# A two-block transformer kernel: weight-panel splits on GpSimd, and the tail of the attention reordered

## The chip, the cores and the metric

The kernel runs on one core of one Trainium2 chip. The metric is the device time of one execution in microseconds (us); lower is better. The engines are TensorE (PE in the profile; PEld is its weight load), VectorE (DVE), ScalarE (ACT), GpSimd (POOL) and SyncE (SP, which here only issues DMAs). They run their own instruction streams and wait for one another through semaphores.

## The reference

One sequence of 512 tokens of width 1024 goes through two blocks, all in float32:

```python
x = x + 0.5 * swiglu(rms_norm(x, ffn1_norm), w_gate, w_up, w_down)          # ffn1
h = rms_norm(x, mix_norm); z = h @ w_in                                     # mixer
g_a, g_b, z_uv, z_q, z_k, z_v = split(z)
y_a = gmlp_chunk_mixer(z_uv, ...)
y_b = diff_attention(q, k, v, ..., b_subln, lam_init)                       # 8 heads, causal
m = sigmoid(g_a) * (y_a @ a_w_proj) + sigmoid(g_b) * (y_b @ b_w_proj)
x = x + m @ w_out
x = x + 0.5 * swiglu(rms_norm(x, ffn2_norm), ...)                           # ffn2
h = rms(x, norm1_w) * (1 + sc1) + sh1                                       # second block
x = x + g1 * (concat(rms(s5(...)), rms(sliding_window_attention(...))) @ w_out)
x = x + g2 * conv_ffn(rms(x, norm2_w) * (1 + sc2) + sh2, ...)               # ffn3
```

## The kernel before

**Products.** Every large product is done in three matmuls. A float32 operand is split in a rounded part (`_hi`, type fp32r) and the rest (`_lo`), and hi·hi, hi·lo and lo·hi are summed in a PSUM bank. Activations lie feature by feature: a tile is 128 features by 512 tokens. Eight tiles make up x or h. Weights come in panels of 128 x 2048 elements, numbered n over the whole kernel, through two buffers (n even and odd): SP loads `w_raw`, ScalarE rounds it to `w_hi` (L615), and VectorE subtracts to get `w_lo` (L1012). This subtraction is called the split of panel n. It counts up the semaphore `w_split`, for which PE waits before it uses the panel, and SP before it loads panel n+2. PE spends about 48 matmuls on a panel, or some more with fewer columns.

**Norms.** An RMS norm (n1 before ffn1, nm before the mixer, n2 before ffn2, p1 before the second mixer, p2 before ffn3) sums squares: GpSimd adds those of the first tiles (L531, L533), ScalarE those of the last two (L627), PE sums over the partitions into bank 7. Then ScalarE takes the root (L629) and rounds the stage's second panel (`panel`), VectorE refines the root in three steps (L1021 to L1023), and for each of eight tiles VectorE scales (L1028), ScalarE rounds to `h_hi` (L636, L638), and VectorE subtracts to get `h_lo` (L1036, L1038). PE starts the stage's first product tile by tile as these come. VectorE's loop splits the second panel of the stage behind the scaling of tile 5. GpSimd splits only panel 0 of the kernel (L518).

**Attention with work beside it.** The eight heads times four query blocks give 32 units u. For each, PE computes the scores of unit u+2 (L1881, L1883), transposes the weights of u (L1892), multiplies values for u-1 (L1616) and then issues `PER_UNIT` = 12 fill matmuls (L1857). The fill is one stream of 480 matmuls: eight tiles of g_a (24 each), eight of a_proj (12 each), eight of g_b (24 each), in turns in banks 4 and 5, so a tile may start when the tile two before it has been taken out of its bank. ScalarE takes out g_a and g_b with a sigmoid (L791), VectorE multiplies a_proj's into `ga` (L1339), both in `beside(u-1)` of the next unit, for the tiles that `beside_done` says have ended in a unit; VectorE's stands behind the two row maxima (L1348) of unit u+2.

**The tail.** Behind the last unit come 24 fill matmuls, meanwhile ScalarE takes the roots for the heads' norm (L831) and VectorE scales heads 0 and 1 (L1381). Then, for each head, PE transposes its four blocks (L1921) into bank 6 or 7 and issues 9 fill matmuls; VectorE multiplies by the gain (L1391), ScalarE rounds to `yb_hi` (L835), VectorE subtracts to `yb_lo` (L1398). When all eight heads and all fill are through, PE runs b_proj: panel 0 and panel 1 one after the other, each over all eight k (`by_k`, L1674), then the other two panels. b_proj's panels 0 and 1 are rounded when g_b's panels 2 and 3 are done.

## Time and profile before

| | |
|---|---|
| median of 3 runs | 1958.39 us (1957.97 to 1959.61) |
| profiled execution | 1957.97 us |
| its span | 1956.1 us |
| PE busy | 1874.0 us, 96% |
| DVE busy | 1122.3 us, 57% |
| ACT busy | 764.0 us, 39% |
| POOL busy | 249.3 us, 13% |
| chain that ended last | PE 87%, DVE 9%, ACT 2% |

The span is the time from the first to the last instruction of the profiled execution. A busy matmul's end is modelled, so neighbouring matmuls overlap in the rows: the time that one takes is the distance between two starts. The granted clock is TensorE's, as a share of 2.4 GHz; it has two levels, so 0.5 is the lower one, 1.2 GHz. In windows of the timeline an idle time in brackets stands before an instruction with what ended it.

### The profile page before, as it was taken

How to read it: one execution, taken by the hardware profiler on the slowest of the kernel's cores; microseconds unless marked ns; L12 is line 12 of the kernel's file. 1: busy time of each engine (PE TensorE's matmuls, PEld its weight loads, DVE VectorE, ACT ScalarE, POOL GpSimd, SP SyncE). 2: the span in 40 equal slices, each digit the busy share in tenths (PEclk: the TensorE clock that was granted, in tenths of full speed). 3: DMA queues.
4: the chain of work that ended last, by engine and by line, in shares of the span. 5: the costliest groups of instructions: out<-in, count | busy, mean ns of one | idle time of the engine just before them, and what ended most of it. 6: DMA issues, size and time to landing. Idle time of an engine off the chain costs nothing.

```text
span 1956.1 us, 22665 instructions
## 1 busy us (share of the span) xinstructions
PE 1874.0 (96%) x8169; PEld 1443.9 (74%) x8169; DVE 1122.3 (57%) x1447; ACT 764.0 (39%) x1077; POOL 249.3 (13%) x241
## 2 busy tenths in 40 slices
PE   8999999999999999999999999997787999999998
PEld 5888888878886778777888888684334768888887
DVE  6566336354555566548777333548998566556533
ACT  4222222243346866224444322333324354455422
POOL 2112001100000000031100000304674300000000
PEclk9999999999999999999999999999998999999999
DMA  6555313233221121235545222432110222223222
GB/s 203 194 172 183 117 60 105 94 115 106 87 86 65 44 65 65 87 107 179 186 141 170 86 86 91 129 108 75 54 54 11 86 65 93 100 86 95 74 88 86
DMA packets 161895, 200.57 MB, mean 103 GB/s; under 512 B 7104, under 2 KB 136490, under 8 KB 161834
## 3 DMA queue, kind: packets, MB, share of 16 engines
q1 hardware_dynamic: 148714, 163.02, 26.2%
q0 software_dynamic: 8672, 28.33, 4.4%
q10 hardware_dynamic: 4448, 8.41, 1.1%
q8 instruction: 37, 0.61, 0.1%
q14 instruction: 24, 0.20, 0.0%
HBM read 189.24 MB, written 10.50 MB: 102 GB/s over the span
## 4 chain that ended last, share of the span: by engine, by line
PE 87%; DVE 9%; ACT 2%; issue 2%; DMA 0%; POOL 0%; DVEq 0%; POOLq 0%; ACTq 0%
PE bank L1674 40%; PE bank L1641 34%; PE bank L1857 6%; DVE sc_a L1523 2%; PE bank L1616 2%; PE bank L1881 1%; DVE sc_v L1532 1%; PE bank L1653 1%; PE bank L1766 1%; DVE tmp L1544 1%; DVE sc_p L1544 1%; PE bank L2069 1%; DVE sc_p L1543 1%; DVE tmp L1028 1%; PE bank L1892 0%
## 5 line engine op out<-in xcount | busy, mean ns | idle before, releaser
L1012 DVE TENSOR_TENSOR w_lo<-w_raw,w_hi 128x2048 fp32r<-128x2048 f32 x157 | 369.7, 2355 | 466.3 <-ACT w_hi L615 466.1
L615 ACT CAST w_hi<-w_raw 128x2048 fp32r<-128x2048 f32 x158 | 301.3, 1907 | 757.7 <-PE bank L1674 367.5
L1674 PE MATMUL bank<-h_hi,w_hi 128*128 128x512 f32 x1120 | 448.7, 401 | 19.4 <-ACT h_hi L638 9.3
L1674 PE MATMUL bank<-h_hi,w_lo 128*128 128x512 f32 x1120 | 445.5, 398 | 0.0
L1674 PE MATMUL bank<-h_lo,w_hi 128*128 128x512 f32 x1120 | 355.3, 398 | 0.1
L1674 PEld LDWEIGHTS bank<-h_hi,w_hi 128*128 128x128 f32 x1120 | 212.6, 190 | 74.4 <-issue 22.8
L1674 PEld LDWEIGHTS bank<-h_lo,w_hi 128*128 128x128 f32 x1120 | 212.0, 189 | 52.1 <-DVE h_lo L1038 0.5
L1674 PEld LDWEIGHTS bank<-h_hi,w_lo 128*128 128x128 f32 x1120 | 212.7, 190 | 50.2 <-issue 0.2
L1641 PE MATMUL bank<-hid_hi,w_lo 128*128 128x512 f32 x528 | 208.8, 396 | 0.0
L1641 PE MATMUL bank<-hid_hi,w_hi 128*128 128x512 f32 x528 | 208.8, 396 | 0.0
L1641 PE MATMUL bank<-hid_lo,w_hi 128*128 128x512 f32 x528 | 208.8, 396 | 0.0
L531 POOL TENSOR_TENSOR tmp<-x 128x512 f32<-128x512 f32 x24 | 28.9, 1203 | 891.7 <-DVE x L1418 440.8
L1641 PEld LDWEIGHTS bank<-hid_hi,w_hi 128*128 128x128 f32 x528 | 99.2, 188 | 24.1
L1641 PEld LDWEIGHTS bank<-hid_hi,w_lo 128*128 128x128 f32 x528 | 99.2, 188 | 24.0
L1641 PEld LDWEIGHTS bank<-hid_lo,w_hi 128*128 128x128 f32 x528 | 99.2, 188 | 23.9
L1641 PE MATMUL bank<-w_hi,h_hi 128*128 128x512 f32 (+1 forms) x272 | 104.3, 383 | 0.0
L1641 PE MATMUL bank<-w_lo,h_hi 128*128 128x512 f32 (+1 forms) x272 | 103.8, 381 | 0.0
L1641 PE MATMUL bank<-w_hi,h_lo 128*128 128x512 f32 (+1 forms) x272 | 103.7, 381 | 0.0
L1616 PE MATMUL bank<-tmp,cT 128*128 128x512 f32 x96 | 59.9, 760 | 32.7 <-POOL tmp L592 20.9
L1101 DVE TENSOR_TENSOR tmp<-tmp,bank 128x512 f32<-128x512 f32 x44 | 28.4, 685 | 96.4 <-PE bank L1674 96.4
L1073 DVE SCALAR_TENSOR_TENSOR mod_acc<-mod_raw,small,mod_acc 128x512 f32<-128x512 f32 x84 | 63.2, 752 | 32.5 <-DMA mod_raw<-in_w_mod 30.2
L511 POOL DMA_DIRECT2D mod_raw<-in_w_mod x96 | 53.0, 552 | 214.0 <-DVE mod_acc L1070 157.9
(368 smaller groups left out, 2590.6 us busy)
## 6 DMA issues: line engine op xcount, KB each, us to landing
w_raw<-in_w_in SPq DMA_DIRECT2D x29, 1024.0 KB, 5.2
mod_raw<-in_w_mod POOLq DMA_DIRECT2D x96, 256.0 KB, 3.6
w_raw<-in_ffn_w_gate SPq DMA_DIRECT2D x22, 1024.0 KB, 6.8
w_raw<-in_ffn_w_up SPq DMA_DIRECT2D x22, 1024.0 KB, 5.4
w_raw<-in_w_up SPq DMA_DIRECT2D x22, 1024.0 KB, 5.1
w_raw<-in_ffn_w_down SPq DMA_DIRECT2D x16, 768.0 KB, 4.6
w_raw<-in_ffn_w_down SPq DMA_DIRECT2D x16, 640.0 KB, 4.3
w_raw<-in_w_out SPq DMA_DIRECT2D x8, 1024.0 KB, 5.1
```

The source lines that it names most:

```text
L511: pool.dma_start(mod_raw[:, k % MOD_SLOTS, :], wm[:, k, bass.ds(i * T + first * T, T)])\
L531: done(pool.tensor_tensor(tmp[:, min(k, 1), :], x[:, k, :], x[:, k, :], ALU.mult))
L615: act.copy(w_hi[i % 2][:], w_raw[i % 2][:]).then_inc(S("w_hi_done"), 1)
L1012: dve.tensor_tensor(w_lo[s][:], w_raw[s][:], w_hi[s][:].bitcast(F32), ALU.subtract).then_inc(S("w_split"), 1)
L1073: ins = dve.scalar_tensor_tensor(mod_acc[:], mod_raw[:, k % MOD_SLOTS, :], small[:, k:k + 1], mod_acc[:], ALU.mult, ALU.add)
L1101: dve.tensor_tensor(tmp[:, 2 + t, :], tmp[:, t, :], B[2 + t][:], ALU.mult).then_inc(S("hid"), 1)
L1523: dve.tensor_tensor(sc_a[:, i, :], a[:], r[:, w, :], ALU.mult).then_inc(S("scan_in"), 1)
L1544: dve.tensor_tensor(scan_product(st, 3), sc_v[:, 3, :], r[:, 0, :], ALU.mult).then_inc(S("scan_q"), 1)
L1616: mm = pe.matmul(out_ap, stationary, moving, start=first and i == 0, stop=last and i == len(terms) - 1)
L1641: mm = pe.matmul(out_ap, stationary, moving, start=first and i == 0, stop=last and i == total - 1)
L1674: mm = pe.matmul(bank[:], w[:, k, at], h[:, k, :], start=k == first and part == 0 and i == 0, stop=k == last and part == 1)
L1857: mm = pe.matmul(beside_bank(name, t)[:], stationary, moving, start=j == 0, stop=j == 3 * k - 1)
```

## The change

It has three edits.

1. The split of the stage's second panel in n1, nm, n2, p1 and p2 leaves VectorE's norm loop. GpSimd does it instead: in n1 behind panel 0's, in nm behind its loads of the gating parameters, in n2, p1 and p2 behind its additions for the norm.
2. `PER_UNIT` is 14 instead of 12. The tail gets the remaining 32 fill matmuls at once, before the first transpose, and none between the heads.
3. In the tail, the transposes go to banks 4 to 7, and b_proj's first two panels are computed head by head between them: panel 0 two heads behind the transposes, panel 1 five. The transposes of heads 0 and 1 wait for g_b's last two tiles to be out of banks 4 and 5. The tile `yb_lo` moves to the place of `h_lo`, and `m_lo` to the former place of `yb_lo`; VectorE waits for the end of g_b before its head loop.

```diff
-        PER_UNIT = 12
-        FIRST_TAIL, PER_HEAD = 24, 9
+        PER_UNIT = 14
...
             split(0)
+            split(1)
...
+            split(BASE["mixer"] + 1)
             pool.wait_ge(S("ws_landed"), 16)
...
             norm("n2", "mixer")
+            split(BASE["ffn2"] + 1)
...
             norm("p1", "ffn2")
+            split(BASE["mix2"] + 1)
...
             norm("p2", "mix2")
+            split(BASE["ffn3"] + 1)
...
-                    if k == 5 and panel is not None:
-                        split(panel)
...
             beside(len(UNITS))
+            dve.wait_ge(S("pe_done"), used(PART["g_b"][0] + 3))
             for h in range(HEADS + 1):
...
-                if h:
-                    beside(len(UNITS) + h)
...
             values(len(UNITS) - 1)
-            beside(FIRST_TAIL)
-
-            for h in range(HEADS):
-                pe.wait_ge(S("o_scaled"), h + 1)
-                if h >= 2:
-                    pe.wait_ge(S("yb_h"), h - 1)
-                for b in range(TB):
-                    mm = pe.transpose(B[6 + h % 2][:, b * P:(b + 1) * P], o_of(h)[:, b, :], ident[:])
-                mm.then_inc(S("yb_t"), 1)
-                beside(PER_HEAD)
+            beside(480 - PER_UNIT * len(UNITS))
 
             n = PART["b_proj"][0]
-            for i in range(2):
-                pe.wait_ge(S("w_split"), n + i + 1)
-                by_k(n + i, [B[2 * i], B[2 * i + 1]], yb_hi, yb_lo, (lambda k: pe.wait_ge(S("yb_split"), k + 1)) if i == 0 else None)
+            lag = 3
+            for h in range(HEADS + 2 + lag):
+                if h < HEADS:
+                    pe.wait_ge(S("o_scaled"), h + 1)
+                    if h < 2:
+                        pe.wait_ge(S("g_b_out"), 7 + h)
+                    if h >= 4:
+                        pe.wait_ge(S("yb_h"), h - 3)
+                    for b in range(TB):
+                        mm = pe.transpose(B[4 + h % 4][:, b * P:(b + 1) * P], o_of(h)[:, b, :], ident[:])
+                    mm.then_inc(S("yb_t"), 1)
+
+                for i in range(2):
+                    if 0 <= h - 2 - lag * i < HEADS:
+                        pe.wait_ge(S("w_split"), n + i + 1)
+                        by_k(n + i, [B[2 * i], B[2 * i + 1]], yb_hi, yb_lo, lambda k: pe.wait_ge(S("yb_split"), k + 1), (h - 2 - lag * i,))
```

Three places show how instructions move. The first is TensorE in the tail, before: one head's transposes of `qT` (which holds the head's output there), its 9 fill matmuls and the next head's transposes.

```order
L1921 MATMUL bank<-ident,qT 128x128 [waits yb_h,o_scaled]
L1921 MATMUL bank<-ident,qT 128x128 x3
L1857 MATMUL bank<-h_hi,w_hi 128x512
L1857 MATMUL bank<-h_lo,w_hi 128x512
L1857 MATMUL bank<-h_hi,w_lo 128x512
L1857 MATMUL bank<-h_hi,w_hi 128x512 [waits g_b_out]
L1857 MATMUL bank<-h_lo,w_hi 128x512
L1857 MATMUL bank<-h_hi,w_lo 128x512
L1857 MATMUL bank<-h_hi,w_hi 128x512
L1857 MATMUL bank<-h_lo,w_hi 128x512
L1857 MATMUL bank<-h_hi,w_lo 128x512
L1921 MATMUL bank<-ident,qT 128x128 [waits yb_h,o_scaled]
```

After the change, TensorE from the last fill matmul on:

```order
L1854 MATMUL bank<-h_hi,w_lo 128x512
L1923 MATMUL bank<-ident,qT 128x128 [waits g_b_out,o_scaled]
L1923 MATMUL bank<-ident,qT 128x128 x3
L1923 MATMUL bank<-ident,qT 128x128 [waits g_b_out,o_scaled]
L1923 MATMUL bank<-ident,qT 128x128 x3
L1923 MATMUL bank<-ident,qT 128x128 [waits o_scaled]
L1923 MATMUL bank<-ident,qT 128x128 x3
L1671 MATMUL bank<-yb_hi,w_hi 128x512 [waits yb_split,w_split]
L1671 MATMUL bank<-yb_hi,w_lo 128x512
L1671 MATMUL bank<-yb_hi,w_hi 128x512
L1671 MATMUL bank<-yb_hi,w_lo 128x512
L1671 MATMUL bank<-yb_lo,w_hi 128x512 x2
```

The fill is gone from between the transposes; three heads' transposes stand in a row, and the first product of b_proj behind them waits for the first `yb_lo` (`yb_split`).

The second is VectorE at the same place, before, from the split of b_proj's first panel on (`stat` gets the roots' reciprocals, the `qT` lines scale a head):

```order
L1012 TENSOR_TENSOR w_lo<-w_raw,w_hi 128x2048 [waits w_split,w_hi_done]
L1376 RECIPROCAL stat<-stat 128x32 [waits at_root]
L1381 TENSOR_TENSOR qT<-qT,stat 128x512 [waits dve_done]
L1381 TENSOR_TENSOR qT<-qT,stat 128x512
L1391 TENSOR_SCALAR tmp<-bank,vec 128x512 [waits yb_t]
L1381 TENSOR_TENSOR qT<-qT,stat 128x512
L1391 TENSOR_SCALAR tmp<-bank,vec 128x512 [waits yb_t]
L1381 TENSOR_TENSOR qT<-qT,stat 128x512
L1398 TENSOR_TENSOR yb_lo<-tmp,yb_hi 128x512 [waits yb_hi_out]
```

And after the change:

```order
L1012 TENSOR_TENSOR w_lo<-w_raw,w_hi 128x2048 [waits w_split,w_hi_done]
L1374 RECIPROCAL stat<-stat 128x32 [waits at_root]
L1379 TENSOR_TENSOR qT<-qT,stat 128x512 [waits dve_done]
L1379 TENSOR_TENSOR qT<-qT,stat 128x512
L1012 TENSOR_TENSOR w_lo<-w_raw,w_hi 128x2048 [waits w_split,w_hi_done]
L1390 TENSOR_SCALAR tmp<-bank,vec 128x512 [waits yb_t,pe_done]
L1379 TENSOR_TENSOR qT<-qT,stat 128x512
L1390 TENSOR_SCALAR tmp<-bank,vec 128x512 [waits yb_t]
L1379 TENSOR_TENSOR qT<-qT,stat 128x512
L1395 TENSOR_TENSOR yb_lo<-tmp,yb_hi 128x512 [waits yb_hi_out]
```

The split of b_proj's second panel now stands ahead of the first head's gain; before it stood within the head loop, behind the gains of the first four heads.

The third is TensorE where tile 4 of a_proj starts (operands `ya_hi`, `ya_lo`), before: it is the first fill matmul of a unit.

```order
L1892 MATMUL bank<-ident,tmp 128x128 [waits at_t_out,at_a]
L1616 MATMUL bank<-vtok,aT 128x128 [waits at_o,at_t_out]
L1616 MATMUL bank<-vtok,aT 128x128 x3
L1857 MATMUL bank<-ya_hi,w_hi 128x512 [waits a_proj_out,w_split]
L1857 MATMUL bank<-ya_lo,w_hi 128x512
```

After the change:

```order
L1889 MATMUL bank<-ident,tmp 128x128 [waits at_t_out,at_a]
L1889 MATMUL bank<-ident,tmp 128x128
L1613 MATMUL bank<-vtok,aT 128x128 [waits at_o,at_t_out]
L1854 MATMUL bank<-ya_lo,w_hi 128x512
L1854 MATMUL bank<-ya_hi,w_lo 128x512
L1854 MATMUL bank<-ya_hi,w_hi 128x512 [waits a_proj_out,w_split]
L1854 MATMUL bank<-ya_lo,w_hi 128x512
```

It now is the third fill matmul of a unit, and waits there for the product of tile 2 (`a_proj_out`).

## Rows read from the trace of the kernel before

**Rows 1.** What TensorE waited for (releaser: total us, times, longest).
```profile
PE bank L1674 <- ACT h_hi L638: 9.3, 2, 4.8
PE bank L1674 <- ACT h_hi L636: 8.9, 2, 4.6
...
PE bank L1766 <- ACT h_hi L636: 4.6, 1, 4.6
```

**Rows 2.** Windows, TensorE: us, busy (instructions), granted clock, DMA share, GB/s.
```profile
24.00:32.00 8.00, 7.77 (x27) 0.79 0.65 234
409.00:417.00 8.00, 7.31 (x25) 0.79 0.11 23
878.00:886.00 8.00, 7.17 (x21) 0.62 0.08 29
1263.00:1271.00 8.00, 7.61 (x27) 0.79 0.75 188
1574.00:1582.00 8.00, 7.70 (x21) 0.60 0.01 2
620.00:745.00 125.00, 125.00 (x692) 1.00 0.17 56
```

**Rows 3.** Timeline of norm n2: start us, us, instruction [idle before, releaser].
```profile
874.97 1.89 ACT L615 CAST w_hi<-w_raw 128x2048 fp32r<-128x2048 f32 x1
...
876.55 0.69 DVE L1023 SCALAR_TENSOR_TENSOR rstd<-tmp,rstd 128x512 f32<-128x512 f32 x1
877.28 1.42 DVE L1028 SCALAR_TENSOR_TENSOR tmp<-x,vec,rstd 128x512 f32<-128x512 f32 x2
...
878.83 0.77 PE L1674 MATMUL bank<-h_hi,w_hi 128*128 128x512 f32 x1 [4.58 <-ACT h_hi L636]
```

**Rows 4.** Timeline, GpSimd's one panel split.
```profile
14.54 4.52 POOL L518 TENSOR_TENSOR w_lo<-w_raw,w_hi 128x2048 fp32r<-128x2048 f32 x1 [11.15 <-ACT w_hi L615]
```

**Rows 5.** Timeline, VectorE and GpSimd where they meet in ffn1's down.
```profile
342.97 2.41 DVE L1012 TENSOR_TENSOR w_lo<-w_raw,w_hi 128x2048 fp32r<-128x2048 f32 x1 [1.30 <-ACT w_hi L615]
...
343.31 3.21 POOL L533 TENSOR_TENSOR tmp<-tmp 128x512 f32<-128x512 f32 x1
...
373.73 1.29 POOL L533 TENSOR_TENSOR tmp<-tmp 128x512 f32<-128x512 f32 x1
...
373.77 3.41 DVE L1012 TENSOR_TENSOR w_lo<-w_raw,w_hi 128x2048 fp32r<-128x2048 f32 x1 [1.30 <-ACT w_hi L615]
```

**Rows 6.** Timeline, attention units of 512 and 128 keys: values, product into ga.
```profile
688.24 0.39 PE L1616 MATMUL bank<-vtok,aT 128*128 128x128 f32 x2
...
689.37 0.68 DVE L1339 TENSOR_TENSOR ga<-ga,bank 128x512 f32<-128x512 f32 x1
...
692.23 0.61 PE L1616 MATMUL bank<-vtok,aT 128*128 128x128 f32 x4
...
692.45 0.68 DVE L1339 TENSOR_TENSOR ga<-ga,bank 128x512 f32<-128x512 f32 x1
```

**Rows 7.** Timeline, TensorE at the first transposes of the tail.
```profile
760.64 0.60 PE L1921 MATMUL bank<-ident,qT 128*128 128x128 f32 x4
...
761.31 0.40 PE L1857 MATMUL bank<-h_lo,w_hi 128*128 128x512 f32 x1
761.55 0.39 PE L1857 MATMUL bank<-h_hi,w_lo 128*128 128x512 f32 x1
```

**Rows 8.** Timeline of the tail, ScalarE and VectorE.
```profile
754.40 1.90 ACT L615 CAST w_hi<-w_raw 128x2048 fp32r<-128x2048 f32 x1 [2.15 <-PE bank L1857]
...
756.34 2.29 DVE L1012 TENSOR_TENSOR w_lo<-w_raw,w_hi 128x2048 fp32r<-128x2048 f32 x1 [7.77 <-ACT w_hi L615]
...
759.45 1.29 DVE L1381 TENSOR_TENSOR qT<-qT,stat 128x512 f32<-128x512 f32 x2
...
761.28 0.75 DVE L1391 TENSOR_SCALAR tmp<-bank,vec 128x512 f32<-128x512 f32 x1 [0.54 <-PE bank L1921]
761.95 0.68 DVE L1381 TENSOR_TENSOR qT<-qT,stat 128x512 f32<-128x512 f32 x1
```

More of the change, by code:

```diff
@@ L197, in overlay @@
             return made
-        h_hi, h_lo, rot, sc_a, sc_v, sc_p = overlay(
+        h_hi, h_lo, yb_lo, rot, sc_a, sc_v, sc_p = overlay(
             2 * KD,
             (0, "h_hi", [P, KD, T], F32R), (KD, "h_lo", [P, KD, T], F32R),
+            (KD, "yb_lo", [P, KD, T], F32R),
             (0, "rot", [P, ROT_SLOTS, 2, T], F32), (2 * ROT_SLOTS, "sc_a", [P, 4, T], F32),
@@ L222, in build @@
         )
-        vg, u_g, ya_hi, ya_lo, qT, kT, vtok, ga, gb, aT, m_hi, m_lo, yb_hi, yb_lo, ln_g, ln_b, wsT, ws_in, bs, qk_raw0, qk_raw1 = overlay(
+        vg, u_g, ya_hi, ya_lo, qT, kT, vtok, ga, gb, aT, m_hi, m_lo, yb_hi, ln_g, ln_b, wsT, ws_in, bs, qk_raw0, qk_raw1 = overlay(
             2 * KF,
@@ L230, in build @@
             (4, "gb", [P, KD, T], F32), (0, "aT", [P, 2, T], F32),
-            (12, "m_hi", [P, KD, T], F32R), (36, "m_lo", [P, KD, T], F32R), (20, "yb_hi", [P, KD, T], F32R), (28, "yb_lo", [P, KD, T], F32R),
+            (12, "m_hi", [P, KD, T], F32R), (28, "m_lo", [P, KD, T], F32R), (20, "yb_hi", [P, KD, T], F32R),
             (12, "ln_g", [P, A_W], F32), (13, "ln_b", [P, A_W], F32),
@@ L340, in build @@
         BESIDE_UNITS = [(name, t, terms) for name, terms in (("g_a", 3 * KD), ("a_proj", 3 * 4), ("g_b", 3 * KD)) for t in range(8)]
-        PER_UNIT = 12
-        FIRST_TAIL, PER_HEAD = 24, 9
+        PER_UNIT = 14
         def beside_done(u):
-            def issued(v):
-                units = min(v, len(UNITS))
-                return PER_UNIT * units + (FIRST_TAIL if v > units else 0) + PER_HEAD * max(v - units - 1, 0)
             at, made = 0, []
@@ L352, in beside_done @@
                 at += terms
-                if issued(u) < at <= issued(u + 1):
+                if PER_UNIT * u < at <= PER_UNIT * (u + 1) or (u == len(UNITS) and at > PER_UNIT * u):
                     made.append((name, t))
@@ L835, in _ @@
                 act.copy(yb_hi[:, h, :], tmp[:, h % 4, :]).then_inc(S("yb_hi_out"), 1)
-                beside(len(UNITS) + 1 + h)
             def parts(name, evacuate=None):
@@ L1012, in split, with norm @@
                 dve.tensor_tensor(w_lo[s][:], w_raw[s][:], w_hi[s][:].bitcast(F32), ALU.subtract).then_inc(S("w_split"), 1)
-            def norm(name, tiles, gain, shift=None, hi=None, lo=None, width=D, panel=None):
+            def norm(name, tiles, gain, shift=None, hi=None, lo=None, width=D):
                 hi, lo = (h_hi, h_lo) if hi is None else (hi, lo)
@@ L1146, in _ @@
             dve.tensor_copy(band[:], B[1][0:NQ, 0:BAND]).then_inc(S("band_made"), 1)
-            norm("n1", x, lambda k: col("ffn1_norm", k), panel=1)
+            norm("n1", x, lambda k: col("ffn1_norm", k))
             def exp(out, v, n):
@@ L1252, in _ @@
                                          lambda: None, lambda: None, lambda: None, lambda: None, s5_eigenvalue, s5_factors))
-            norm("nm", x, lambda k: col("mix_norm", k), panel=BASE["mixer"] + 1)
+            norm("nm", x, lambda k: col("mix_norm", k))
             def part_splits(name):
@@ L1390, in _ @@
                     dve.wait_ge(S("yb_t"), h + 1)
-                    dve.tensor_scalar(tmp[:, h % 4, :], B[6 + h % 2][:], col("b_subln", 0), 1.0 - LAM_INIT, ALU.mult, ALU.mult).then_inc(S("yb_h"), 1)
+                    dve.tensor_scalar(tmp[:, h % 4, :], B[4 + h % 4][:], col("b_subln", 0), 1.0 - LAM_INIT, ALU.mult, ALU.mult).then_inc(S("yb_h"), 1)
                 if h + 2 < HEADS:
                     scale(h + 2)
-                if h:
-                    beside(len(UNITS) + h)
                 if h:
@@ L1420, in _ @@
                     split(n + i + 2)
-            norm("n2", x, lambda k: col("ffn2_norm", k), panel=BASE["ffn2"] + 1)
+            norm("n2", x, lambda k: col("ffn2_norm", k))
             swiglu("ffn2")
@@ L1430, in _ @@
                 done(dve.scalar_tensor_tensor(gain2[:, i, :], mod[:, at:at + 8], 1.0, cols(name), ALU.add, ALU.mult))
-            norm("p1", x, lambda k: gain2[:, 0, k:k + 1], lambda k: mod[:, k:k + 1], panel=BASE["mix2"] + 1)
+            norm("p1", x, lambda k: gain2[:, 0, k:k + 1], lambda k: mod[:, k:k + 1])
             n, panels, _ = PART["u2"]
@@ L1584, in _ @@
                     split(n + i + 2)
-            norm("p2", x, lambda k: gain2[:, 1, k:k + 1], lambda k: mod[:, 24 + k:25 + k], panel=BASE["ffn3"] + 1)
+            norm("p2", x, lambda k: gain2[:, 1, k:k + 1], lambda k: mod[:, 24 + k:25 + k])
             base = BASE["ffn3"]
```

## The prediction

> **What bounds the kernel now.** I read the list of what TensorE (PE) waited for first. Nearly all its waits between matmul stages are five single ones, one at the head of each RMS norm (two in the first row, two in the second, one in the third), 4.3 to 4.8 us each [rows 1]; no later tile of a norm appears there. So PE sets the end, and in a norm it is held by a chain ACT, VectorE (DVE), ACT, until the first tile of h is there. Then the busy time by windows: over 125 us of the attention loop PE has no idle time at a granted clock of 1.00, while in the 8 us behind each norm's wait the clock is 0.60 to 0.79 [rows 2]: PE runs part of them at 1.2 GHz instead of 2.4. The third view is the timeline of the norm n2 [rows 3]: ACT's rounding of the second weight panel begins right behind the root and ends at 876.86; DVE updates rstd from 876.55 to 877.24 and makes the first tile from 877.28, and PE starts at 878.83.
>
> Edits 1 to 3 below are the panel splits moved to GpSimd (POOL), the attention loop with 14 fill matmuls per unit, and the tail behind it.
>
> **Edit 1, five splits from DVE to POOL.** Removed from DVE: one split, 2.29 us where it runs undisturbed [rows 8], behind the sixth tile of each of n1, nm, n2, p1, p2. PE lists no wait there [rows 1], so what DVE saves lies beside PE's work: 0. Added on POOL: the same subtraction, 4.52 us in the one instance that exists [rows 4]. It can start when ACT's rounding is done, 876.86 in n2, so 0.4 us before DVE asks for its first tile at 877.28, while DVE is still in the rstd update [rows 3]. What follows rests on rows of two engines that meet: a POOL addition from 373.73 and a DVE split from 373.77 overlap; the split reports 3.41 instead of 2.29 us, ending 2.16 us after POOL's end at 375.02. The other way round, DVE begins at 342.97 and POOL's addition at 343.31 takes 3.21 instead of 1.29 us [rows 5]. So two such instructions, both reading two SBUF operands, go one after the other, and the one that asked first goes first. In n2, POOL asks at about 876.95, gets its turn at 877.24 when the rstd update ends, and holds it until 877.24 + 4.52 - 0.15 = 881.6 (0.15 is start-up that overlaps the waiting, 1.29 against 3.21 - 2.07 = 1.14 in [rows 5]). DVE's first tile then ends at 881.6 + 0.69 - 0.13 = 882.2 instead of 878.0: 4.2 us later, and ACT's rounding and PE's start with it. The other four norms have the same chain at the same spacing (in n1 POOL falls one DVE instruction earlier, before the rstd update, with the same price). 5 x 4.2 = 21.0 us. Bounds: no row shows a hold longer than 1.3 us. If POOL gave way in pieces of that length, DVE's one waiting instruction would lose 1.2 us, 5 x 1.2 = 6; above, 4.6 each, 23. I take 21.0, because both pairs show waiting to the end of the instruction.
> The Trainium skill (SBUF — State Buffer, "Who interferes with whom") says that a DVE instruction with two SBUF inputs and a GpSimd instruction that reads SBUF exclude each other for the whole instruction, and that issue order decides who blocks. By it the term is 21.0 and rival (a) falls away. The trace agrees for holds of 1.3 us, 3.41 against 2.29 us [rows 5]; no row shows one of 4.5.
>
> Queued behind POOL's new waits: in n1 the band store and four mod_raw loads, about 5 us later, in n2 an iota, a cast and the loads, in p1 the loads of the S5 matrices and two memsets, about 7 us later, used by DVE only after both u2 panels, over 20 us on. The chain itself has moved by 4.2 us, so I count nothing for these. In nm the masking of ws_in stays behind the split as it stood behind the loads.
> The clock after a longer wait: PE already restarts at the low level in all five. A window of 8 us at mean clock c costs 8 x (1 - c): 1.7, 1.7, 3.0, 1.7, 3.2 us [rows 2]. I leave these as they are; had all five the cheapest or the dearest, it would be -3 or +5 us.
>
> **Edit 2, 14 fill matmuls per unit instead of 12.** The total stays at 480, and PE is without idle time in the loop [rows 2], so the loop's extra 64 matmuls are taken from the tail: 0 by themselves. But the tiles of a_proj, 12 matmuls each, no longer end with a unit. PE may start tile t only after DVE has multiplied tile t-2 out of its bank, which DVE does one unit later, behind the two row maxima of that unit. With 14 per unit, a_proj begins at matmul 192, so its tile 4 starts at matmul 240, position 2 of unit 17, and needs tile 2 (ended in unit 16); tile 5 starts at position 0 of unit 18. In a unit of the same key count as 17, PE's values start at 688.24 and the fill about 0.15 us later; position 2 is two matmuls of 0.233 us on (the spacing of two fill matmuls, 761.31 to 761.55, [rows 7]), 688.9; DVE's multiplication is from 689.37 to 690.05: PE waits 1.2 us. For one like unit 18 the fill would start at about 692.6, DVE's multiplication ends at 693.13: 0.6 us [rows 6]. Sum 1.8 us. Below, 0, if DVE has time in hand; above, 3, if tiles 2, 3 and 6, which come out within 0.3 us, wait as well.
>
> **Edit 3, the tail.** Before, each head's four transposes are followed by 9 fill matmuls, 2.1 us, which cover DVE's and ACT's chain; the transposes cost PE 761.31 - 760.64 - 0.233 = 0.43 us (761.31 is the second fill matmul) [rows 7], and from here to b_proj PE does not wait. After, all fill is gone before the transposes, and b_proj's own products are the cover; its first product needs the first yb_lo. Counted from E, the end of the last fill matmul: ACT rounds the second b_proj panel, and DVE splits it 1.94 us after that begins (754.40 to 756.34) [rows 8], E+2.0; this split now stands ahead of the head loop on DVE. DVE's first scaled tile starts 2.2 us on, E+4.2. Then 0.67 (tile to scale, 761.28 to 761.95), 0.6 (scale to the next, 1.29 for two of 0.69, [rows 8]), 0.67, 0.6, and yb_lo of 0.69: E+7.4, PE starts at E+7.5. Its own work would let it start at E - 0.17 + 3 x 0.43 = E+1.1. New wait: 6.4 us. Then DVE's head period, 0.67 + 0.6 + 0.6 = 1.87, against PE's 6 x 0.233 + 0.43 = 1.83 for three heads: with jitter 0.3 us; from the fourth step on PE has 12 matmuls and leads. After such a pause PE restarts at the low clock: 1.7 to 3.2 us by [rows 2], part under DVE's period: 2.0. Together 8.7; bounds 6 (the wait alone) and 10.5. The next panel: its split is ready four DVE instructions of 0.69 and 2.29 us, 5.0 us, after panel 0's products end, PE still has 24 x 0.233 = 5.6 us of panel 1: no wait. The moved tiles yb_lo and m_lo change addresses, not sizes, and DVE's wait for g_b's end is past by then: 0.
>
> **The sum.** 21.0 + 1.8 + 8.7 = 31.5 us. The profiled execution took 1957.97 us (span 1956.1, 1.9 around it), 0.4 under the median of the runs; so 1957.97 + 31.5 = 1989.5 us.
>
> **Rivals.**
> (a) The sharing gives way in pieces: edit 1 costs 6 instead of 21: 1974.5 us. For it: no long hold is on record. Against: both pairs in [rows 5] wait to the end. 0.07.
> (b) POOL never meets the chain, since DVE is first and its instructions follow within 0.04 us: edit 1 costs 0, 10.5 remain: 1968.5. Against: POOL's 343.31 got in as soon as the one DVE instruction ended. 0.04.
> (c) The tail is covered, because DVE's scaling and the panel's rounding run earlier than I have it: only 22.8 us, 1980.8. Against: the last fill matmul frees the panel's buffer, so nothing of that chain can start before E. 0.04.
> (d) Faster: DVE's five removed splits are what PE waits for, and the tiles behind the sixth come 2.2 us sooner each: 5 x 2.2 = 11 us off, if neither the sharing nor the tail costs anything: 1947.0. It decides only if PE stood behind the sixth tile, of which [rows 1] shows nothing. 0.02.
> (e) More than one DVE instruction per norm is held (the cast of rot_t, the mask of ws_in, p1's loads then late), and every restart is at the dearest clock: 1997 and more. 0.03.
> The forecast has 0.80, own range 1981 to 1997.
>
> **Range and chances.** The likeliest case gives 1989.5. Downwards (c) and part of the spread of edit 1 belong in, (a) and (b) mostly stay out with 0.13 together with (d); upwards the bounds 23, 3, 10.5 and 3 of clock give 1997.5. Range 1977 to 1998. A measurement of this kernel can tell about 0.2%, 4 us. All cases but (d) lie above that, unless (b) and (c) come together, for which I set aside 0.01: faster 0.02, same 0.01, slower 0.97.
>
> **What would show it.** Edit 1: in each norm one DVE instruction of 128x512 reporting about 5 us beside a POOL split of 4.5, and PE's first wait 8.5 to 9 us instead of 4.3 to 4.8; wrong, if those waits stay. Edit 2: two short waits of PE for DVE's product into ga, in the units of 512 and 128 keys of the a_proj stretch. Edit 3: three gaps of PE around the first transposes, 6 us in sum, the last ended by yb_lo, and slow matmuls after it. If POOL's split reports 8 us instead and DVE none, POOL was the one that waited, and (a) or (b) holds.

## The result, and the profile after

The changed kernel takes 1989.97 us (median of 4 runs, 1988.44 to 1991.02); the kernel before takes 1958.45 (1957.97 to 1959.61) beside it. The ratio is 1.0161, interval 1.0148 to 1.0173: 31.5 us slower. The forecast was 1989.5. Below, its terms are held against the trace one at a time, because a sum can be right with parts that are not; here it partly is so.

The profiled execution took 1990.19 us (span 1988.5, granted clock 0.978; before 1957.97, 1956.1 and 0.985). PE's busy time hardly moved (1876.0 us, before 1874.0), so the loss is idle time. The list of what PE waited for, in the kernel after (releaser: total us, times, longest), answers [rows 1]:

```profile
PE bank L1671 <- ACT h_hi L639: 17.6, 2, 8.9
PE bank L1671 <- ACT h_hi L637: 17.1, 2, 8.7
...
PE bank L1763 <- ACT h_hi L637: 8.7, 1, 8.7
...
PE bank L1923 <- DVE qT L1379: 2.4, 1, 2.4
PE bank L1923 <- ACT gb L792: 2.2, 1, 2.2
...
PE bank L1854 <- DVE ga L1337: 1.4, 2, 1.1
PE bank L1889 <- DVE tmp L1361: 1.1, 1, 1.1
PE bank L1671 <- DVE yb_lo L1395: 1.0, 2, 0.8
...
PE bank L1671 <- DVE w_lo L1012: 0.7, 1, 0.7
```

The first three rows are the five norm waits. They sum to 43.4 us, against 22.8 in [rows 1]: 20.6 us of longer waits for edit 1. The rest, but for the last row, are new and belong to edits 2 and 3: in the attention loop 2.5 us (ga and tmp), in the tail 5.6 us (gb, qT, yb_lo). Norm n2 in the timeline of the kernel after (start us, us, instruction, in brackets the idle time before and its releaser) answers [rows 3]:

```profile
899.52 0.69 DVE L1023 SCALAR_TENSOR_TENSOR rstd<-tmp,rstd 128x512 f32<-128x512 f32 x1
900.25 5.53 DVE L1028 SCALAR_TENSOR_TENSOR tmp<-x,vec,rstd 128x512 f32<-128x512 f32 x2
...
899.90 4.67 POOL L514 TENSOR_TENSOR w_lo<-w_raw,w_hi 128x2048 fp32r<-128x2048 f32 x1 [13.18 <-ACT w_hi L616]
...
905.91 0.76 PE L1671 MATMUL bank<-h_hi,w_hi 128*128 128x512 f32 x1 [8.68 <-ACT h_hi L637]
```

POOL asks at 899.90, while DVE updates rstd. DVE's two normalisations then report 5.53 us from 900.25 instead of 1.42, so 4.11 us more, and PE waits 8.68 instead of 4.58. DVE is held; POOL's row shows no stretch of several microseconds (4.67 against 4.52 in [rows 4]).

The clock behind the five waits and in the attention loop, in windows of the kernel after (PE only, columns as in [rows 2]):

```profile
29.00:37.00 8.00, 7.98 (x23) 0.62 0.69 250
420.00:428.00 8.00, 8.00 (x27) 0.74 0.37 123
906.00:914.00 8.00, 8.00 (x29) 0.82 0.73 258
1293.00:1301.00 8.00, 8.00 (x25) 0.69 1.01 223
1608.00:1616.00 8.00, 8.00 (x28) 0.75 0.34 119
635.00:760.00 125.00, 122.43 (x664) 1.00 0.18 60
```

The five still show both clock levels mixed, 0.62 to 0.82 against 0.60 to 0.79 in [rows 2], in another order; 8 x (1 - c) sums to 11.0 us against 11.3. The windows start between 0.8 us ahead of and 0.5 us behind the first matmul, so this is only a rough comparison. The loop, fully busy before, now has 2.57 us of idle time.

Where the time went can be read by stages, from the end of one of PE's waits to the end of the next (us, each from the profiled execution). The columns E1 to E3 are the first three experiments.

| stage | before | after | E1 | E2 | E3 |
|---|---|---|---|---|---|
| start to n1 | 24.23 | 29.02 | 28.96 | 24.24 | 24.79 |
| n1 to nm | 385.46 | 390.88 | 390.86 | 386.02 | 386.40 |
| nm to attention | 196.32 | 196.72 | 196.71 | 196.31 | 196.82 |
| attention to w_out (m_lo) | 224.81 | 237.17 | 225.02 | 237.25 | 233.92 |
| w_out to n2 | 48.01 | 52.12 | 52.12 | 48.00 | 48.01 |
| n2 to p1 | 384.56 | 386.96 | 387.16 | 386.11 | 386.03 |
| p1 to p2 | 310.91 | 314.62 | 313.77 | 311.01 | 310.99 |
| p2 to the end | 381.80 | 381.01 | 380.60 | 380.66 | 380.74 |

A stage that no edit touches can still differ by 1 to 1.5 us from one profile to the next, as the last row shows: E2 and E3 leave p2 and all behind it as before, and take 1.1 us less. The sections on E7 and on the hardware say where two such differences come from. So a stage's difference of this size shows an effect of an edit only where a wait or a clock stands beside it.

### The profile page after: what moved, and what is told of

Its sections match the earlier page's. It is cut to its first block, busy times and chain, and to the rows that moved or that the text cites. A ratio compares the mean times of both kernels' runs of the same rounds, so it can differ in the third digit from the quotient of the medians.

```text
span 1988.5 us, 22680 instructions
## 1 busy us (share of the span) xinstructions
PE 1876.0 (94%) x8169; PEld 1445.1 (73%) x8169; DVE 1132.6 (57%) x1442; ACT 770.1 (39%) x1081; POOL 273.7 (14%) x246
## 4 chain that ended last, share of the span: by engine, by line
PE 85%; DVE 10%; ACT 2%; issue 2%; DMA 0%; POOL 0%; DVEq 0%; POOLq 0%; ACTq 0%
PE bank L1671 40%; PE bank L1638 33%; PE bank L1854 6%; DVE sc_a L1520 2%; PE bank L1613 1%; DVE tmp L1028 1%; PE bank L1878 1%; DVE sc_v L1529 1%; PE bank L1650 1%; PE bank L1763 1%; DVE tmp L1541 1%; DVE sc_p L1541 1%; PE bank L2070 1%; DVE sc_p L1540 1%; ACT w_hi L616 0%
## 5 line engine op out<-in xcount | busy, mean ns | idle before, releaser
L1012 DVE TENSOR_TENSOR w_lo<-w_raw,w_hi 128x2048 fp32r<-128x2048 f32 x152 | 359.1, 2362 | 472.5 <-ACT w_hi L616 472.3
L1613 PE MATMUL bank<-tmp,cT 128*128 128x512 f32 x96 | 57.2, 729 | 33.4 <-POOL tmp L592 23.3
```

The source lines that it names most:

```text
L1012: dve.tensor_tensor(w_lo[s][:], w_raw[s][:], w_hi[s][:].bitcast(F32), ALU.subtract).then_inc(S("w_split"), 1)
L1613: mm = pe.matmul(out_ap, stationary, moving, start=first and i == 0, stop=last and i == len(terms) - 1)
```

## The experiments

Twelve kernels ran. Times are medians; "before" is the kernel before, run beside them: 1958.76 us with E1, E2, E5 and E4, 1959.98 with E3, E6, E7 and E8, 1960.15 with E11, E9 and E10, 1959.32 with E12. The rivals: the loss sits in the move of the split itself rather than in its meeting with the norm; the loss is mostly in the tail; the lower clock after a wait is a price of its own.

### E1: edit 1 alone

```diff
+            split(BASE["ffn2"] + 1)
...
-            norm("n2", x, lambda k: col("ffn2_norm", k), panel=BASE["ffn2"] + 1)
+            norm("n2", x, lambda k: col("ffn2_norm", k))
```

The first line is GpSimd's, the other two are VectorE's; the same at n1, nm, p1 and p2.

> The kernel before with the first edit alone: the five splits of the second weight panel behind the norms n1, nm, n2, p1, p2 go from DVE to POOL; attention's tail is as before. Theory H (POOL's 4.7 us subtract, started ahead of DVE's normalising, holds DVE for its whole length, and TensorE's wait for the first h_hi grows from 4.3-4.75 to 8.5-8.9 us five times): +21 us (20 to 22.5), 1979.5 us, and all five long waits in the trace. Rival T (most of the loss is in the tail, the five longer waits are partly given back by the missing DVE split): +8 or less. Rival C (the restart's lower clock adds to it): over +24.

Measured 1977.95 us: +19.2 us, ratio 1.0096 (1.0079 to 1.0113). All five waits stand as in the kernel after (8.46, 8.69, 8.69, 8.86, 8.70 us). That is 20.6 us more wait, a little above what the runs lost. In the stage behind n2 the wait for w_lo (1.24 us before) is gone: n2 to p1 grew 2.6, not 4.1 us. So theory H holds, with a small gain from the missing DVE split that the forecast had set to nothing. The wait for w_lo is the only part of that gain that a row names.

### E2: edits 2 and 3 alone

The diff is that of the change without edit 1.

> The kernel before with the second and third edits alone: 14 instead of 12 fill matmuls a unit and the head transposes interleaved with the b_proj products; all splits after norms stay on DVE. Additivity: what after lost over the first edit, +10.5 by the forecast's terms and +12.4 by the stretch from the attention's start to the wait for m_lo in the profile of after: 1969 to 1971 us. Rival (the edits interact: part of the 12.4 came from POOL's splits): +8.7 or less, 1967. The new waits (L1923 <- gb, L1923 <- qT, L1854 <- ga, L1889 <- tmp) should all stand here as they do in after.

Measured 1971.94 us: +13.2 us, ratio 1.0068 (1.0051 to 1.0085). Every new wait is there: 1.09 and 0.34 for ga, 1.15 for tmp, 2.19 for gb, 2.37 for qT, 0.84 for yb_lo. The stage attention to w_out is 237.25 us, as in the kernel after (237.17). 19.2 + 13.2 = 32.4 against 31.5 in the whole: the edits add up within what the runs can tell.

### E3: as E2, with 12 fill matmuls a unit

```diff
-        PER_UNIT = 14
+        PER_UNIT = 12
```

> As the run with the second and third edits alone, but with 12 fill matmuls a unit again, so the 96 that are left of the 480 run between the last unit and the first head transposes. The difference to that run (1971.9) is edit 2 as it acts in attention: the waits for ga (1.09 and 0.34) and for tmp (1.15) should vanish. Theory of separate terms: 2 to 3 us less than 1971.9, 1969.5 (1968.5 to 1970.5). Rival (edit 2 also makes the tail's wait: with 96 matmuls ahead of the transposes DVE's chain of scales and gb is ready, and the waits of 2.19 for gb and 2.37 for qT go too): 1965 or less. Rival (the fill matmuls cost the same wherever they stand and the waits of edit 2 were covered later): 1972.

Measured 1969.33 us, 2.6 us less than E2 (ratio to before 1.0047, 1.0030 to 1.0064); each against the kernel before of its own runs, +9.4 and +13.2, the difference is 3.8. The waits for ga and tmp are gone, 1.09 + 0.34 + 1.15 = 2.58 us, and the stage is 3.3 us shorter (233.92 against 237.25). The waits of the tail stand unmoved in the timeline of E3, though 96 fill matmuls now run ahead of the first transposes:

```profile
782.43 0.63 PE L1920 MATMUL bank<-ident,qT 128*128 128x128 f32 x4 [2.19 <-ACT gb L787]
785.43 1.12 PE L1920 MATMUL bank<-ident,qT 128*128 128x128 f32 x4 [2.37 <-DVE qT L1376]
787.38 0.77 PE L1668 MATMUL bank<-yb_hi,w_hi 128*128 128x512 f32 x1 [0.83 <-DVE yb_lo L1392]
```

So fill placed in front does not cover the tail: its chain starts at the end of the last fill matmul, however many there are. The two terms are separate, and edit 3 alone costs 224.81 to 233.92, 9.1 us, in its stage.

### E4: edit 1 with POOL starting late

```diff
             norm("n2", "mixer")
+            pool.wait_ge(S("norm_split"), NORM["n2"] + KD)
+            split(BASE["ffn2"] + 1)
```

The same at nm, p1 and p2; n1's split stays on DVE.

> The first edit for nm, n2, p1 and p2 alone (n1's split stays on DVE), and POOL waits until DVE has split all eight tiles of the norm before it starts. Theory H (the loss is the meeting of POOL's split with DVE's normalising, not the move): the four waits for h_hi are back at 4.3 to 4.8 us, and the time is +1 us (-1 to +4), 1959.5. Rival W (POOL delivers the low half of the second panel too slowly, or DVE is held at its next work just as long): +10 or more, with a wait for w_lo of some us behind each norm. Rival G (taking a 2.2 us subtract off DVE inside the norm gains): -2 or lower.

Measured 1970.08 us, +11.3 us: my +1 was wrong, although the first waits are back at 4.58, 4.57, 4.75 and 4.59 us. The stage from n2 to p1 takes 9.05 us more than before, the p1 to p2 stage 1.1 and that behind nm 0.9. PE's and POOL's rows of E4 behind n2:

```profile
912.69 0.36 PE L1702 MATMUL bank<-ones_r,mod_hi 128*128 128x2 f32 x1 [6.35 <-DVE mod_lo L1086]
...
890.22 4.60 POOL L518 TENSOR_TENSOR w_lo<-w_raw,w_hi 128x2048 fp32r<-128x2048 f32 x1 [24.10 <-DVE h_lo L1044]
894.76 0.55 POOL L503 IOTA rot_ti<- 128x512 int32 x1
895.38 0.61 POOL L504 CAST rot_t<-rot_ti 128x512 f32<-128x512 int32 x1
896.18 1.32 POOL L511 DMA_DIRECT2D mod_raw<-in_w_mod  x2 [0.19 <-issue]
```

POOL stood 24.10 us waiting for the norm, and behind that wait stood its loads of mod_raw. They now start at 896.18, 15.0 us behind PE's first matmul of n2 (881.19); in the kernel before they start at 873.90, 4.9 us ahead of it (878.83). PE meets the first mod step before its data are made, and waits 6.35 us. The expectation had counted what POOL's wait protects and not what queues behind it. E8 takes n2 out.

### E8: E4 without n2

```diff
-            pool.wait_ge(S("norm_split"), NORM["n2"] + KD)
-            split(BASE["ffn2"] + 1)
...
+            norm("n2", x, lambda k: col("ffn2_norm", k), panel=BASE["ffn2"] + 1)
```

> The late form of the first edit (POOL starts its split once DVE has split all eight tiles of the norm) at nm, p1 and p2 only; n1 and n2 keep their split on DVE. Reading of the late form's trace: 9 of its 11 us lie behind n2, where POOL's loads for mod_raw stand in its queue behind the delayed split and TensorE then waits 6.35 us for mod_lo; the three other places cost 0.7 to 1.2 us each. Theory Q (queue behind the wait): 1960.5 (1959 to 1962). Rival L (the late split holds DVE in its next work just as long, wherever it stands): 1966 or more. Rival N (a DVE without that split gains): 1958 or less.

Measured 1962.47 us, +2.5 us, ratio 1.0012 (1.0002 to 1.0022). 8.8 of E4's 11.3 us have gone with n2, as theory Q has it. E8 takes the late split and the late loads at n2 away together; that the loads were the cause rests on E4's rows, no run moves them alone. Where the split on POOL runs behind the norm's eight tiles, it holds nothing that PE waits for; what is left are waits for its w_lo, 0.79 us at nm and 1.21 at p1. It also gains nothing.

### E5: edit 1 with POOL's split in four pieces

```diff
-                pool.tensor_tensor(w_lo[s][:], w_raw[s][:], w_hi[s][:].bitcast(F32), ALU.subtract).then_inc(S("w_split"), 1)
+                for q in range(4):
+                    own = slice(q * T, (q + 1) * T)
+                    ins = pool.tensor_tensor(w_lo[s][:, own], w_raw[s][:, own], w_hi[s][:, own].bitcast(F32), ALU.subtract)
+                ins.then_inc(S("w_split"), 1)
```

> The first edit alone, with each of POOL's splits cut into four instructions of 512 columns (all of POOL's weight splits are cut so). Theory H1 (DVE is held out for the length of one POOL instruction): DVE gets in between the pieces, the first wait grows by about one piece, 1.1 to 1.5 us, instead of 4.2: +9 us (6 to 11), 1967. Rival H2 (the two engines share a rate over the whole split, whatever its instructions): +19 to +22 as with one instruction, 1979. Rival H3 (POOL queues its pieces back to back and DVE never gets in): also +21, but with the DVE instruction held 4.9 us in the trace.

Measured 1969.89 us, +11.1 us (ratio 1.0055, 1.0038 to 1.0072), against +19.2 for one instruction. POOL and DVE in the timeline of E5 at n2:

```profile
883.84 6.47 POOL L520 TENSOR_TENSOR w_lo<-w_raw,w_hi 128x512 fp32r<-128x512 f32 x4 [13.17 <-ACT w_hi L623]
...
884.19 3.30 DVE L1036 SCALAR_TENSOR_TENSOR tmp<-x,vec,rstd 128x512 f32<-128x512 f32 x2
887.41 1.76 DVE L1044 TENSOR_TENSOR h_lo<-tmp,h_hi 128x512 fp32r<-128x512 f32 x1
889.10 1.76 DVE L1036 SCALAR_TENSOR_TENSOR tmp<-x,vec,rstd 128x512 f32<-128x512 f32 x1
890.78 0.68 DVE L1044 TENSOR_TENSOR h_lo<-tmp,h_hi 128x512 fp32r<-128x512 f32 x1
```

The four pieces take 6.47 us instead of 4.67: they take turns with DVE's instructions, each of which reports about 1.0 us more (1.76 against 0.68 for h_lo) as long as pieces are left, and 0.68 again from 890.78. The hold is that of one instruction. It comes out at +11 and not +9, at the edge of the range of H1. The first wait grows by 0.88 at four of the norms and by 1.83 at n1, and four times PE also waits 0.5 to 0.6 us for the first h_lo: 7.4 us in all. The missing 3.7 us are in no wait. The granted clock has a share in them: in the 8 us from the first matmul of n1 and of n2 it is 0.50 in E5, so TensorE stays at the lower level throughout, against 0.80 and 0.67 before, and n1 to nm grows by 3.66 us where the waits in it grow by 1.5.

### E11: edit 1 with DVE going first

```diff
+            pool.wait_ge(S("norm_h"), NORM["n2"] + 1)
             split(BASE["ffn2"] + 1)
```

The same at all five norms.

> The first edit alone, with POOL waiting for DVE's first normalised tile before it starts its split, at all five norms: DVE has asked first. Theory H (whoever starts first holds the other out for one whole instruction; DVE has no lead of 4 us anywhere in a norm): TensorE's five first waits are back at 4.3 to 4.8 us, and a new wait for the first h_lo stands behind each, about 4.2 us less the 1.3 us that TensorE had in hand, 2.9 us; together +14 us (11 to 17) over the kernel before, 1973. Rival F (the hold matters only ahead of the first tile, afterwards TensorE's matmuls cover it): +5 or less, 1964. Rival S (the split slows DVE wherever it runs, so the loss is as before): +19, 1978.

Measured 1976.27 us, +16.1 us (ratio 1.0085, 1.0070 to 1.0101). PE, POOL and DVE in the timeline of E11 at n2:

```profile
887.49 4.96 POOL L518 TENSOR_TENSOR w_lo<-w_raw,w_hi 128x2048 fp32r<-128x2048 f32 x1 [14.35 <-DVE tmp L1038]
...
888.10 4.90 DVE L1046 TENSOR_TENSOR h_lo<-tmp,h_hi 128x512 fp32r<-128x512 f32 x1
...
888.21 0.77 PE L1684 MATMUL bank<-h_hi,w_hi 128*128 128x512 f32 x1 [4.58 <-ACT h_hi L646]
...
893.05 1.22 PE L1684 MATMUL bank<-h_lo,w_hi 128*128 128x512 f32 x2 [2.80 <-DVE h_lo L1046]
```

PE's first wait is back at 4.58 us. POOL now gets its turn behind DVE's first two tiles, and h_lo, which asks next, reports 4.90 us instead of 0.68. The wait for it is 2.7 to 2.8 us at four norms (1.11 at nm), where 2.9 had been expected. POOL's 4.96 here counts the time until DVE's running instruction was over. The five waits sum to 12.1 us, and 16.1 were lost. The clock goes with the rest: in the 8 us from the first matmul it is 0.50 or 0.51 at all five norms (0.62 to 0.81 before), where a second wait now begins 2 us behind the end of the first. The window of n2 in E11:

```profile
888.21:896.21 8.00, 5.20 (x12) 0.50 0.30 93
```

E5 and E11 move nothing but the length or the place of POOL's instructions, at all five norms, and the loss goes from 19 to 11 and 16. E8 puts three of the five behind the norm's tiles and leaves the other two on DVE, and loses 2.5. It is the meeting, and the instruction is its unit. How much of the loss in E5 and E11 is clock was not measured by a run.

### E6: DVE's split of the b_proj panel moved into the head loop

```diff
             scale(1)
-            beside(len(UNITS))
...
                     scale(h + 2)
+                if h == 3:
+                    beside(len(UNITS))
```

> As the run with the second and third edits alone, with DVE's one weight split that stands ahead of the head loop moved behind head 3 in that loop. Theory (TensorE's waits for gb and qT at the first transposes are DVE's backlog, of which the split is 2.2 us): 2 us less, 1970 (1969 to 1971), with the wait for qT down to about 0.2. Rival (that wait is bound by ACT's evacuation into gb and not by DVE): no change, 1972. Rival (the split now comes too late for the b_proj panel or holds up the heads): slower than 1973.

Measured 1971.56 us, 0.4 under E2: nothing that can be told apart. PE's rows of E6:

```profile
785.76 1.06 PE L1921 MATMUL bank<-ident,qT 128*128 128x128 f32 x8 [2.19 <-ACT gb L787]
788.52 0.76 PE L1669 MATMUL bank<-yb_hi,w_hi 128*128 128x512 f32 x1 [1.70 <-DVE yb_lo L1393]
...
796.24 0.47 PE L1669 MATMUL bank<-yb_hi,w_hi 128*128 128x512 f32 x1 [2.50 <-DVE yb_lo L1393]
```

The wait for qT did vanish, so the split was in that chain, but its 2.28 us came back behind head 3, as 2.50 us for yb_lo. The theory had the chain right and the spare room wrong: DVE has no 2.3 us in hand in the loop either. The last rival had said so; the price was the same, not a higher one. The wait for gb didn't move. In the kernel after it is ACT's: the rounding of the panel stands ahead of it and can't begin before the last fill matmul has left the panel's buffer, as ACT's and DVE's rows of the kernel after show:

```profile
791.73 1.90 ACT L616 CAST w_hi<-w_raw 128x2048 fp32r<-128x2048 f32 x1 [3.28 <-PE bank L1854]
793.53 0.59 ACT L792 ACTIVATE gb<-bank 128x512 f32<-128x512 f32 x1
...
793.66 2.29 DVE L1012 TENSOR_TENSOR w_lo<-w_raw,w_hi 128x2048 fp32r<-128x2048 f32 x1 [5.40 <-ACT w_hi L616]
795.87 0.74 DVE L1390 TENSOR_SCALAR tmp<-bank,vec 128x512 f32<-128x512 f32 x1
```

### E9: E3 with PE kept busy in the tail's waits

```diff
+            def busy(count):
+                for _ in range(count):
+                    pe.matmul(B[7][:], h_hi[:, 0, 0:P], h_hi[:, 0, :], start=True, stop=True)
...
+                busy({1: 8, 2: 9}.get(h, 0))
...
+                busy(3 if h == 2 else 0)
```

So 8 matmuls stand ahead of head 1's transposes, 9 ahead of head 2's, and 3 ahead of the first b_proj product.

> As the run of the second and third edits with 12 fill matmuls a unit (1969.3 us, attention to m_lo 9.1 us longer than before, of which 5.6 us are listed waits), with 8, 9 and 3 matmuls of 128x512 added in TensorE's waits for gb, qT and the first yb_lo; they write a bank that is free there, no result changes. Theory (about 2.5 us of the 9.1 are matmuls at the lower clock behind those waits, at 0.50 and 0.75): 2 us less, 1967.3 (1966.3 to 1968.3), granted clock 1.00 there. Rival (DVE's chain of 1.9 us a head sets the pace there, and faster matmuls only wait for yb_lo): no change, 1969.3, with more waits for yb_lo. Rival (the filler overruns): slower, 1970.5 or more.

Measured 1966.25 us, 3.1 under E3. The windows of the 8 us in the middle of the tail, first of E3, then of E9 (PE only):

```profile
784.00:792.00 8.00, 5.74 (x19) 0.57 0.41 131
```

```profile
784.00:792.00 8.00, 6.82 (x35) 1.00 0.40 131
```

The clock is full, and attention to w_out takes 232.20 instead of 233.92 us: 1.7 us is what the lower clock cost there (the forecast had 2.0). The first b_proj product starts where it did, 179.4 us into the stage in both, so all of it is gained behind the waits. The other 1.5 us of the difference lie in n2 to p1 (384.53 against 386.03), where the code is the same; the last section names them.

### E7, E10, E12: PE kept busy in the norms' waits

These start from the kernel before and ask what the clock after a wait is worth.

```diff
+            def keep_busy(n, count=16):
+
+                pe.wait_ge(S("w_split"), n + 1)
+                w = w_hi[n % 2]
+                for _ in range(count):
+                    pe.matmul(B[5][:], w[:, 0:P], w[:, 0:T], start=True, stop=True)
...
             norm("n2")
+            keep_busy(BASE["ffn2"])
```

E7 has it at all five norms, E10 at n1, nm and p2, E12 at all but n2.

> The kernel before, with 16 matmuls of 128x512 added in each of the five waits of 4.3 to 4.8 us for the first h_hi; they go into a bank that nobody reads, so no result changes. Theory (a long wait also costs afterwards: in the 8 us behind each of the five the granted clock was 0.65 to 0.84, which is 1.3 to 2.8 us each): with TensorE busy the clock stays near 1 there and the time falls by 8 to 11 us less what the filler overruns its wait, 1949 (1947 to 1953). Rival (the granted clock falls for work that is done as well, or the filler overruns and gives it all back): 1958 to 1962. If the theory holds, the 4.2 us by which the first edit lengthens each wait is pure idle time and not clock.

> The kernel before with the 16 added matmuls at n1, nm and p2 only. In the run with all five, the granted clock behind the waits rose from 0.60 to 0.79 to 1.00, but 1.0 to 1.5 us waits for h_lo came up, and the stage behind n2 became longer. Theory D (DVE's pace sets most of that stretch, so full clock returns about 0.7 to 1.1 us a norm of the 1.7 to 3.2 us that the clock windows name; the n2 and p1 stages pay it back with waits for mod_lo): 2.5 us below the kernel before of the same runs (1.5 to 3.5). Rival C (the clock is worth what the windows say): 5 to 8 us below. Rival Z (nothing at all is returned): within 1 us.

> The kernel before with the 16 added matmuls at n1, nm, p1 and p2, so all but n2. Theory (n2's filler is what lengthened the stage behind it by 2.8 us in the run with all five, by a later mod step; p1's own returns 1.0 us in the stage p1 to p2): 3 to 3.5 us below the kernel before of the same runs, with TensorE at the end of p1's wait no later than in the kernel before and 1 us gained from there to p2. Rival (p1's filler overruns its wait and is itself what lengthened that stage): 1 to 2.5 us below, with the end of p1's wait about 1.5 us later than without it.

Measured: E7 1959.03 us, ratio 0.9991 (0.9982 to 1.0001); E10 1957.09, ratio 0.9988 (0.9979 to 0.9997); E12 1957.14, ratio 0.9989 (0.9980 to 0.9998). The windows of E7 behind n2 and p2, against 0.62 and 0.60 in [rows 2], and two of PE's rows of E7 right there:

```profile
878.00:886.00 8.00, 6.76 (x28) 1.00 0.02 8
...
1574.00:1582.00 8.00, 7.06 (x31) 1.00 0.00 0
```

```profile
886.07 0.73 PE L1681 MATMUL bank<-h_lo,w_hi 128*128 128x512 f32 x2 [1.13 <-DVE h_lo L1036]
...
1583.63 0.73 PE L1681 MATMUL bank<-h_lo,w_hi 128*128 128x512 f32 x2 [1.43 <-DVE h_lo L1038]
```

The clock went to 1.00, and my 8 to 11 us did not come. With faster matmuls PE gets ahead of DVE and waits up to 1.5 us for h_lo (0.6 at nm), behind the sixth tile where DVE does the panel split. The stages say what full clock is worth. From nm to the attention, E7, E10 and E12 each take 195.59 us, 0.7 less than the 196.32 before, where the window names 1.7. From p2 to the end the stage goes with its clock, also where the code is the same (granted clock in the 8 us from the first matmul of p2):

| run | at p2 | clock | p2 to the end, us |
|---|---|---|---|
| before | no filler | 0.62 | 381.80 |
| E6 | no filler | 0.70 | 381.14 |
| E2, E3, E9 | no filler | 0.81, 0.82, 0.82 | 380.66, 380.74, 380.65 |
| E7, E10, E12 | 16 matmuls | 1.00 | 380.67, 380.68, 380.68 |

So the filler gains 1.1 us over the profile before, and nothing over a profile in which the clock came back sooner by itself: from 0.62 to 0.81 the clock gave 1.1 us back, from 0.82 to 1.00 nothing. E10 is 3.1 us faster than the kernel before by the medians, 2.4 by the ratio (0.6 to 4.1), at the edge of what can be told. In E7 the stage n2 to p1 grew by 2.8 us, with 1.30 us for mod_lo. E12, with p1's filler and without n2's, has that stage at 384.51, and E10, with neither, at 384.28: so p1's filler does not overrun, and the growth goes with n2's. E12's forecast of 3 to 3.5 us missed, as it gains 2.2 by the medians. What p1's filler returned can't be read. The stage p1 to p2 is 309.94 with it (E12), but 310.00 (E10) and 309.87 (E6) without it, and 310.91 to 311.01 without it before and in E2, E3 and E9.

## Why the prediction was right, point by point

**The sum.** 1989.97 against 1989.5 is closer than the terms are. By the runs, edit 1 costs 19.2 us where 21.0 stood, and edits 2 and 3 cost 13.2 where 10.5 stood: one too dear by 1.8, the other too cheap by 2.7, and the two misses nearly cancel. The mechanisms are those of the forecast, but for a third stall in edit 2 and a small gain in edit 1 that it lacked; that the total met the number to half a microsecond is luck.

One reading at its head was wrong without touching the sum: the five norm waits are 22.8 us, not nearly all of what TensorE waits for. The same list of the kernel before has these rows, which the change leaves much as they were (23.3 and 10.1 us after):

```profile
PE bank L1616 <- POOL tmp L592: 20.9, 10, 5.9
PE bank L1616 <- DVE u L1549: 11.8, 3, 3.9
```

**Edit 1: 21.0 us.** Each first wait was to grow by 4.2 us, to 8.5 to 9 us. It grew by 4.18, 4.11, 4.10, 4.11 and 4.11. The forecast came from a DVE instruction held for 1.3 us and a POOL one held for 2.1 ([rows 5], so the bound "no row shows a hold longer than 1.3 us" was too low); the step that carried it, a hold to the end of the instruction, now has its own row, with DVE held in a 4.67 us instruction, and three variants that turn on it. By the Trainium skill (SBUF — State Buffer, "Who interferes with whom") a DVE instruction with two SBUF inputs and a GpSimd instruction that reads SBUF exclude each other for whole instructions, and issue order decides who waits. E1 agrees on the length (4.1 us a norm), E5 on the unit (1.0 us with pieces), E11 on the order (h_lo, which asked behind POOL, was the one held). Rivals (a) and (b), 1974.5 and 1968.5, needed edit 1 at 6 us and at none; it measured 19.2.
Mis-sized here: "what DVE saves: 0". The wait for w_lo behind n2, 1.24 us before, is not there in E1 and 0.68 in the kernel after. The change in the clock, set at nothing, was small in sum but not at each place: n1 to nm grew by 5.42 us, 1.3 more than nm's wait, and p2 to the end fell by 0.8; n1's window went from 0.79 to 0.62 and p2's from 0.60 to 0.75. The clock there changes without any edit too (E3, with n1 as before, has 0.67 at n1 and n1 to nm at 386.40), so these runs don't show that edit 1 moved it.

**Edit 2: 1.8 us, from two stalls of 1.2 and 0.6.** The two are there, 1.09 and 0.34 us. The step that failed is the count: there is a third, 1.14 us, where PE's transposes of the weighed scores wait for tmp. DVE's rows of the kernel after show what stood ahead of it:

```profile
730.54 0.68 DVE L1337 TENSOR_TENSOR ga<-ga,bank 128x512 f32<-128x512 f32 x1
731.13 2.29 DVE L1012 TENSOR_TENSOR w_lo<-w_raw,w_hi 128x2048 fp32r<-128x2048 f32 x1
...
734.18 0.62 DVE L1361 SCALAR_TENSOR_TENSOR tmp<-tmp,stat 128x384 f32<-128x384 f32 x1
...
734.85 0.55 PE L1889 MATMUL bank<-ident,tmp 128*128 128x128 f32 x3 [1.14 <-DVE tmp L1361]
```

A product into ga and a panel split now fall into one unit between the row maxima and the difference of the two probabilities. The forecast followed tiles, and not where panel splits land in the units. That this is what held tmp rests on the rows; no run moved that split. E3 gives 2.6 us for the whole term by the medians, inside its bounds of 0 to 3, and 3.3 by the stage, above them; the 0.7 us between have no row.

**Edit 3: 8.7 us.** PE's first b_proj product was put at 7.5 us behind the last fill matmul. In E2 that matmul starts at 781.17 and ends at 781.6 by its row, and the product starts at 789.15: 7.6 us. The list shows 5.4 of the 6.4 us as waits, since part of the time is slow transposes (1.12 against 0.63 us for four). Jitter was 0.3, measured 0.20; the clock 2.0, measured 1.7 by E9. The stage grew by 9.1 us in E3. Rival (c), a covered tail, is out by the same rows. About 0.7 us of the 9.1 remain that no experiment names.

**The rest.** The loads of mod_raw that move behind POOL's split were counted at nothing. In E1 they start at 893.95, level with PE's first matmul of n2 (893.67), and no wait for mod_lo appears; E4 shows the price once they are 15 us behind it. Rival (d), faster, needed PE to stand behind the sixth tile: it does so only when its clock is full, in E7. Rival (e) had DVE held more than once per norm. In n2 it is, by a little: h_lo reports 0.99 us at 905.80 beside POOL's cast of rot_t, 0.3 more than before. Its time of 1997 was not reached.

## What to carry to other kernels

In these runs a DVE instruction with two SBUF operands and a GpSimd one of the same kind ran one after the other, up to 4.1 us of hold for a DVE instruction of 0.7. So before work is handed to GpSimd, look at what DVE does on the critical path from the moment when GpSimd can start. Cutting the work into four left 11 of 19 us of the loss; placing it behind the critical work left 2.5, for three of the five places, once nothing was queued behind the new wait. No place on GpSimd was faster than leaving the split on DVE. Filler matmuls covered the tail's chain while they stood between its steps; all of them ahead of it covered nothing, as the chain starts where the last of them ends (E3). And a granted clock below 1 is no sum to be won back until it is clear that the engine that feeds TensorE could go faster.
